# Two self attentions in one stream of units, with another opening and another end

## The edit

Both self attentions become one list. Chunk units now cover 256 queries (84 units in place of 72, at most two key tiles each), and `weave` puts them between the differential units as soon as their projections are done. The projections go in halves ("part", then the unit itself) after every unit by a quota, all through bank 7; chunk values accumulate in bank 6; all scores use pairs p0 and p1. VectorE empties five of six of these projections instead of two of three. x, mem and w_mq arrive transposed from the host and all weights packed so that a partition's part is contiguous, so the transposes `xtr`, `mtr` and `wqt` and their evictions are gone; the first weights and x arrive in quarters. In the MLP VectorE multiplies relu's output by the PSUM tile instead of by itself. The last layer norm takes its mean from the add's accumulator and its variance from a `Square` on ScalarE; for tiles 0 to 11 the rest is on VectorE, for 12 to 14 on VectorE, ScalarE and GpSimd; tile 15 stays as it was.

```diff
 # the stream: one list of units, made when the program is built
-CHUNK_UNITS = [("c", G, hp, kts) for G in range(NG) for hp in range(4) for kts in chunk_steps(G)]
-ATT = DIFF_UNITS + CHUNK_UNITS
+def chunk_steps(g):
+    if g == 0:
+        return [(0, 1)]
+    if g == 1:
+        return [(3, 0), (2, 1)]
+    return [(2 * g - 2, 2 * g - 3), (2 * g, 2 * g - 1), (2 * g + 1, 2 * g - 4)]
+CHUNK_UNITS = [("c", g, hp, kts) for G in range(NG) for hp in range(4) for g in (2 * G, 2 * G + 1)
+               for kts in chunk_steps(g)]
+def fill_order():
+    groups = []
+    for G in range(NG):
+        units = [("vb", t) for t in range(max(3, 4 * G), 4 * G + 4)] + [("qk", c, G) for c in range(8, 16)]
+        groups.append([x for u in units for x in (("part", u), u)])
+    memory = [("km", i) for i in range(4)] + [("vt", i) for i in range(4)]
+    last = [x for u in memory for x in (("part", u), u)]
+    last += [("kp", h, i) ...] + [("vp", half, h, mt) ...]
+    return groups, last
+def weave():
...
+        can = bool(chunk) and ready_at.get(chunk[0][1] // 2, 10 ** 6) + 5 <= n
+        owed += max(0, len(chunk) - 6) / max(1, len(chunk) + len(diff) - 6) if can else 0
+        if can and (not diff or owed >= 1.2 or (closed and owed >= 0.2)):
+            items.append(chunk.pop(0))
...
+        if groups:
+            quota += 1.0 if len(groups) == 4 else 0.8 if len(groups) == 3 else 0.5
+        else:
+            quota += 0.56 if last and last[0][0] not in ("kp", "vp") else 0.75
...
+ATT, FILLS = weave()
 # attention_order: scores run ahead of the values
+    for m in range(len(ATT) + 1):
+        if m + 2 < len(ATT):
+            o.append(("A", m + 2))
+        if m:
+            values(m - 1)
 # psum_plan
-        elif k == "A" and it[1] < N_DIFF:
+        elif k == "A":
             take(it, f"p{it[1] % 2}")
         elif k == "V":
             if opens(it[1]):
-                take(group_of(it[1]), "p2")
-        elif k in ("A", "ct") or (k == "dt" and chunk_turn[0]):
-            take(it, ("p0", "p1", "p3")[chunk_turn[0] % 3])
+                take(group_of(it[1]), "p2" if ATT[it[1]][0] == "d" else "b6")
+        elif k == "part":
+            take(it[1], "b7")
...
-                slot = f"b{6 + turn[0] % 2}"
+                slot = "b7"
 # opening: x, mem, w_mq come transposed and all weights packed, [128, 4096] to a piece
-    o = [("ang",), ("lam", 0), ("wld", 0)] + [("xld", t) for t in range(4)] + [("wld", 1)]
-    o += [("xld", t) for t in range(4, 8)] + [("wld", 2)]
+    o = [("ang",), ("sin",), ("lam", 0)]
+    o += [("ld", s, j) for j in range(4) for s in ("w0", "x0")]
+    o += [("ld", s, j) for s in ("w1", "x1") for j in range(4)] + [("ld", "w2", 0), ("xld", 2), ("xld", 3)]
+    o += [("va", t) for t in range(4)] + [("qk", c, 0) for c in range(4)] + [("rot", c, 0) for c in range(4)]
...
+            def quad(items, arrays):       # four projections, a quarter of the inputs at a time
+                banks = [claim(u) for u in items]
+                for j in range(4):
+                    for s in arrays:
+                        e.wait_ge(s_part[s][j], 16)
+                    for u, b in zip(items, banks):
+                        for q in (2 * j, 2 * j + 1):
+                            i = e.matmul(PS[b], lhs, rhs, start=q == 0, stop=q == KC - 1)
...
-                if k == "xtr":
-                    e.wait_ge(s_xb[t % 8], 16 * (t // 8 + 1))
-                    b = claim(it)
-                    done(transposes(b, [xb[t % 8][:, c * 128:(c + 1) * 128] for c in range(KC)]), it)
...
-                elif k == "mtr":
-                    done(transposes(b, [MB[:, it[1], c * 128:(c + 1) * 128] for c in range(KC)]), it)
...
-                elif k == "wqt":
-                    done(transposes(b, [w[:, r, (d % 4) * 128:(d % 4 + 1) * 128] for r in range(KC)]), it)
 # who empties the projections of the stream
-            emptied_by[it] = "act" if n % 3 == 2 else "dve"
+            emptied_by[it] = "act" if n % 6 == 5 else "dve"
 # MLP, ScalarE and VectorE
-                    empties(e.activation(rl[n % 2].rearrange("p (t n) -> p t n", t=2), pspair(b), AF.Relu), it)
+                    e.activation(rl[n % 2].rearrange("p (t n) -> p t n", t=2), pspair(b), AF.Relu).then_inc(s_relu, 1)
-                    e.tensor_tensor(HID[G][:, 2 * jj:2 * jj + 2, :], r2, r2, ALU.mult).then_inc(s_sq, 1)
+                    empties(e.tensor_tensor(HID[G][:, 2 * jj:2 * jj + 2, :], r2, pspair(b), ALU.mult), it)
 # last layer norm
-NORM3 = ["d" if t % 2 == 0 else "p" for t in range(12)] + ["p", "d", "p", "v"]
+FINAL3 = ["v"] * 12 + ["p", "p", "p", "v"]
 # ScalarE, tiles 0 to 14
+                        step(e.activation(junk, X[t], AF.Square, bias=nmr[:, 2, t:t + 1], accum_out=dev3[:, t:t + 1]))
+                        step(e.activation(r1, dev3[:, t:t + 1], AF.Ln, scale=1.0 / D, bias=epsc))
+                    if FINAL3[t] == "p":
+                        e.activation(xg[t % 3], xg[t % 3], AF.Identity, scale=r1).then_inc(s_xn[2], 1)
 # VectorE, tiles 0 to 14 (no bn_stats)
+                        i = e.scalar_tensor_tensor(x2, x2, 1.0, pspair(b), ALU.mult, ALU.add, accum_out=sum3[:, t:t + 1])
+                        e.tensor_scalar(nm, sum3[:, t:t + 1], -1.0 / D, None, ALU.mult).then_inc(s_mean, 1)
+                        e.scalar_tensor_tensor(xg[t % 3], X[t], nm, GB[2][:, 0, :], ALU.add, ALU.mult).then_inc(s_gam, 1)
+                elif k == "l3" and it[1] < NT - 1 and FINAL3[it[1]] == "v":
+                    e.scalar_tensor_tensor(X[t], xg[t % 3], rstd[:, 2, t:t + 1], GB[2][:, 1, :], ALU.mult,
+                                           ALU.add).then_inc(s_fin[t], 1)
 # GpSimd, tiles 12 to 14
+                    e.tensor_tensor(X[t], xg[t % 3], GB[2][:, 1, :], ALU.add).then_inc(s_fin[t], 1)
```

More of the change, by code:

```diff
@@ new lines, in weave @@
+def weave():
+    groups, last = fill_order()
+    diff, chunk = list(DIFF_UNITS), list(CHUNK_UNITS)
+    items, slots, ready_at = [], [], {}
+    owed, quota = 0.0, 0.0
+    closed = False
+    while diff or chunk:
+        n = len(items)
+        can = bool(chunk) and ready_at.get(chunk[0][1] // 2, 10 ** 6) + 5 <= n
+        owed += max(0, len(chunk) - 6) / max(1, len(chunk) + len(diff) - 6) if can else 0
+        if can and (not diff or owed >= 1.2 or (closed and owed >= 0.2)):
+            items.append(chunk.pop(0))
+            owed -= 1
+            closed = False
+        else:
+            u = diff.pop(0)
+            closed = not diff or diff[0][1:3] != u[1:3]
+            items.append(u)
+        slot = []
+        if groups:
+            quota += 1.0 if len(groups) == 4 else 0.8 if len(groups) == 3 else 0.5
+        else:
+            quota += 0.56 if last and last[0][0] not in ("kp", "vp") else 0.75
+        while quota >= 1 and (groups or last):
+            quota -= 1
+            slot.append(groups[0].pop(0) if groups else last.pop(0))
+            if groups and not groups[0]:
+                ready_at[NG - len(groups)] = n
+                groups.pop(0)
+        slots.append(slot)
+    slots[-1] += last
+    return items, slots
@@ L62, in segments @@
+ATT, FILLS = weave()
+DIFF_AT = [m for m, u in enumerate(ATT) if u[0] == "d"]
+CHUNK_AT = [m for m, u in enumerate(ATT) if u[0] == "c"]
 def segments(m):
@@ L123, in heads, with whole @@
         return out
[L125 to L150, removed]
+    o += heads(0, 1) + heads(1, 0) + heads(1, 1)
+    o += heads(0, 2, [("va", t) for t in range(8, 12)]) + heads(0, 3, [("va", t) for t in range(12, 16)])
+    o += heads(1, 2) + heads(1, 3)
+    return o + [("vb", 0)] + [("rot",) + u for u in turned] + [("vb", 1), ("vb", 2)]
 def attention_order():
-    fills = fill_order()
     o = [("A", 0), ("A", 1)]
     later = {}
+    half = []
+    def whole():
+        if half:
+            o.append(half.pop())
     def values(m):
         o.append(("V", m))
-        if m == 96:
+        if m == 10:
             o.append(("bt",))
@@ L165, in values @@
                 long = DIFF_SEQ[DIFF_SEQ.index(g) - 1]
-                apart = (1, 2, 2, 3, 4, 6, 7) if g != DIFF_SEQ[-1] else (1, 3, 4, 6, 9, 11, 12)
-                for n, unit in zip(apart, (("sq", long), ("sq", g), ("rs", long, g), ("nm", long), ("nm", g), ("dt", long),
-                                           ("dt", g))):
+                for n, unit in zip((1, 2, 5, 7, 8, 12, 13), (("sq", long), ("sq", g), ("rs", long, g), ("nm", long), ("nm", g),
+                                                            ("dt", long), ("dt", g))):
                     later.setdefault(m + n, []).append(unit)
[L170 to L191, removed]
+            if kind == "c" and g % 2 == 1:
+                later.setdefault(m + 2, []).append(("ct", g // 2, h))
+        for unit in later.pop(m, []):
+            if unit[0] in ("dt", "ct"):
+                whole()
+            o.append(unit)
+        for unit in FILLS[m]:
+            if unit[0] == "part":
+                o.append(unit)
```

(100 more changed lines are left out.)

322 lines of the change are left out of this document (141 added, 181 removed).

## What the kernel has to compute

```python
# x [8, 2048, 1024], mem [8, 256, 1024]; one layer; matmuls in the kernel are bf16
h = x @ w_in                                  # [1024, 3072]: qa, ka, va, qb, kb, vb (512 columns each)
ya = diff_attention(rope(qa), rope(ka), va)   # 4 heads, 2 score maps of dim 64 each, values 128;
                                              # causal by chunks of 64; softmax0 - lam * softmax1; rms_norm
yb = chunk_rel_attention(qb, kb, vb)          # 8 heads, dim 64: own chunk of 64 and the 8 before, relative bias
x = LN(alpha * x + concat(ya, yb) @ w_o)
x = LN(alpha * x + memory_cross_attention(x, mem))   # 4 heads of 256, 256 memory tokens
x = LN(alpha * x + square(relu(x @ w_up)) @ w_down)  # 4096 wide
```

## The kernel as it stood

| | |
|---|---|
| median of 3 runs | 1139.91 us (1138.61 to 1299.53) |
| profiled execution: its own time | 1139.86 us |
| profiled execution: span of its slowest core (core 4) | 1138.3 us |
| mean granted TensorE clock, core 4 | 0.966 of full speed |
| TensorE busy in the span | 1031.0 us (91%) |
| VectorE, ScalarE, GpSimd busy | 581.2, 500.4, 348.6 us |

### One profiled run, no edit

One profiled execution on the slowest core, in us unless ns is written; L12 is line 12 of the kernel. 1 busy time (PEld: TensorE's weight loads), 2 busy tenths in 40 slices (PEclk: granted clock), 3 DMA queues, 4 the chain that ended last, 5 costly groups with the idle time before them and its releaser, 6 DMA issues.

```text
span 1138.3 us, 19274 instructions; the slowest of 8 cores (1131.0 to 1138.3 us)
## 1 busy us (share of the span) xinstructions
PE 1031.0 (91%) x6814; PEld 530.5 (47%) x6912; DVE 581.2 (51%) x874; ACT 500.4 (44%) x622; POOL 348.6 (31%) x284
## 2 busy tenths in 40 slices
PE   2899998999978677799999899999999999999994
PEld 1444455555755344444444444444444444444441
DVE  3244433434455766575565465933333333335897
ACT  1544455566657678646385857300320031013342
POOL 3244401202130300016539684920000000001686
PEclk9999999999989778799999999999999999999997
DMA  9902602020764930200004203041350225020122
GB/s 133 224 12 38 112 1 38 2 39 1 108 89 66 217 119 2 90 24 1 1 1 75 37 1 75 1 74 23 52 74 1 39 36 75 1 37 19 75 94 111
DMA packets 40812, 63.07 MB, mean 55 GB/s; under 512 B 2320, under 2 KB 28176, under 8 KB 40720
## 3 DMA queue, kind: packets, MB, share of 16 engines
q0 software_dynamic: 31760, 38.28, 22.6%
q1 hardware_dynamic: 8960, 23.56, 6.0%
HBM read 89.62 MB, written 8.39 MB: 86 GB/s over the span
## 4 chain that ended last, share of the span: by engine, by line
PE 77%; DVE 9%; issue 6%; ACT 5%; DMA 1%; POOL 1%; DVEq 0%; ACTq 0%; POOLq 0%
PE psall L760 59%; PE psall L848 6%; PE psall L819 3%; PE psall L966 2%; PE psall L827 2%; PE psall L860 2%; DMA arena<-x 1%; PE psall L766 1%; ACT arena L1087 1%; DVE arena L1413 1%; DVE psall L1310 1%; DVE arena L1335 1%; PE psall L934 1%; DVE arena L1220 1%; DVE arena L1388 1%
## 5 line engine op out<-in xcount | busy, mean ns | idle before, releaser
L760 PE MATMUL psall<-arena 128*128 128x512 bf16 (+1 forms) x3491 | 768.0, 375 | 24.6 <-ACT arena L1042 5.6
L760 PEld LDWEIGHTS psall<-arena 128*128 128x128 bf16 x3584 | 347.3, 98 | 413.1 <-issue 31.5
L1120 ACT ACTIVATE arena<-psall 128x1024 f32<-128x1024 f32 x64 | 65.1, 1022 | 300.7 <-PE psall L760 300.2
L1388 DVE TENSOR_TENSOR arena<-arena 128x1024 bf16<-128x1024 f32 x64 | 108.4, 1706 | 109.5 <-ACT arena L1120 109.1
L1057 ACT ACTIVATE arena<-psall 128x1024 bf16<-128x1024 f32 (+1 forms) x144 | 132.7, 975 | 65.7 <-PE psall L819 65.5
L673 POOL TENSOR_TENSOR arena<-arena 128x1024 f32<-128x1024 f32 x32 | 82.2, 2570 | 90.7 <-ACT arena L1092 90.7
L1413 DVE TENSOR_TENSOR arena<-arena,psall 128x1024 f32<-128x1024 f32 x47 | 57.3, 1219 | 71.5 <-PE psall L760 71.4
L848 PE MATMUL psall<-arena 128*128 128x129 bf16 x1088 | 77.6, 222 | 10.6 <-DVE arena L1211 9.2
L675 POOL TENSOR_TENSOR arena<-arena 128x1024 f32<-128x1024 f32 x32 | 80.0, 2501 | 4.6
L1062 ACT ACTIVATE arena<-psall 128x1024 bf16<-128x1024 f32 (+1 forms) x72 | 70.0, 1000 | 23.8 <-DVE psall L1310 23.6
L848 PEld LDWEIGHTS psall<-arena 128*128 128x128 bf16 x1088 | 64.4, 99 | 30.7 <-issue 28.4
(11 more groups left out here) (117 smaller groups left out, 841.9 us busy)
## 6 DMA issues: line engine op xcount, KB each, us to landing
arena<-x SPq DMA_DIRECT2D x4, 2048.0 KB, 10.9
arena<-w_up POOLq DMA_DIRECT2D x8, 1024.0 KB, 12.4
arena<-w_down POOLq DMA_DIRECT2D x8, 1024.0 KB, 10.0
out<-arena SPq DMA_DIRECT2D x15, 512.0 KB, 2.7
arena<-w_in POOLq DMA_DIRECT2D x6, 1024.0 KB, 13.5
arena<-x POOLq DMA_DIRECT2D x16, 256.0 KB, 19.8
arena<-lnp SPq DMA_DIRECT2D x3, 1024.0 KB, 7.0
arena<-arena SPq DMA_DIRECT2D x32, 64.0 KB, 5.6
```

Source lines behind the costliest of these rows:

```text
L760: i = e.matmul(out, lhs, rhs, start=n == 0, stop=n == len(pairs) - 1)
L1120: empties(e.activation(rl[n % 2].rearrange("p (t n) -> p t n", t=2), pspair(b), AF.Relu), it)
L1388: e.tensor_tensor(HID[G][:, 2 * jj:2 * jj + 2, :], r2, r2, ALU.mult).then_inc(s_sq, 1)
```

## A guess before measuring

TensorE was taken to bound the kernel, busy 1031.0 of 1138.3 us. Opening 12, transposes 19, attention idle time 30, clock 20 and end 4 sum to 85 us, so 1055 us, 8 times in 10 between 1035 and 1082.

## Timing with the edit

The edit cost 2.0% of the run time.

The changed kernel takes 1162.2 us (median of 4 runs, 1161.75 to 1162.63). The ratio to the kernel before is 1.0201, 95% interval [1.0177, 1.0226]: it is 2% slower. Times and ratios from here on are those of undisturbed runs; single executions of the same kernels in a slower state, of up to 1300 us, are left out. The profiled execution's slowest core is core 1, span 1160.2 us, mean granted clock 0.969.

What follows compares the result with a forecast made beforehand.

Steps and rivals of the forecast that it cites:

- the opening: Start of the kernel: with quarters of x and weights TensorE starts near 8 us instead of waiting 19.6; gain 12 us.
- the attention term: Self attentions, 150 to 500 us: even spreading leaves 20 us idle of some 50; gains 30 us idle time, 20 clock.
- The clock: Self attentions: low clock stretches TensorE's busy time by about 22 us; even work gives 20 us back.
- all transposes: 208 of 336 transposes go (128 of x, 16 of mem, 64 of w_mq): 19 us of TensorE's work on the path.
- Memory transposes, MLP and end: mem and w_mq transposes within the 19 us; MLP's cheaper square off the path; fewer passes behind the last matmul, 4 us.
- The way to the other side: Attention stream: 84 chunk units each stall TensorE about 1.3 us, clock near 0.8; about 1165 us; slower given 0.02.

## Afterwards

### Why the prediction was wrong

The prediction was 1055 us (1035 to 1082) from a sum of 85 us of gains. Measured were 1162.2 us: 22 us slower where 85 us faster was forecast. Of the 107 us between the two, about 89 lie between the first score and the first output projection, and about 18 in the opening.

**The main cause.** In the woven stream one PSUM bank serves every projection, every memory product and every transpose of an attention output, and TensorE walks its list in order. Whenever VectorE or ScalarE is late to empty that bank, everything behind stands still: 40.5 us of idle time before the users of the bank, 0.6 us with the old stream put back. With a second bank, freed by letting the differential accumulators overlap (their values are then wrong, the instructions the same), the kernel took 1129.5 us instead of 1162.2 (ratios to the kernel before 0.989 and 1.020), a gain of 33 to 36 us, and the idle time before those users fell to 7.2 us. That turns the loss against the kernel before into a gain of 1%. It does not bring back the forecast: the rest of the miss is the next point.

**The step that failed** is the attention term: "I leave 20 us idle. That gives 30 us of idle time and 20 of clock." The stretch from the first score to the first output projection was to shrink by 50 us (and by some 7 more for 80 of the transposes) and grew by 31.8 (349.0 to 380.8 us). TensorE stood idle 66.4 us there, not 20, and no woven kernel that was run came below 47 us on its slowest core: with the second bank it was 47.1, with the second bank and pairs 55.1, chiefly scores waiting for Exp. The prediction saw the single bank and the two score pairs and put no price of their own on them. It also took TensorE's fullness from one row, 39.5 of 40 us; over 150 to 300 us it was busy 142.7 of 150. It reasoned with totals (300 us of TensorE, 230 each of ScalarE and VectorE), and neither of the two is full: they are busy 221 and 179 us of 381. But an engine that is half idle on the average can still be late by 1 to 3 us at the moment that counts.

**TensorE's own work was not the same work.** The sum took TensorE's busy time as fixed by its matmuls. Two differential units and a projection with nothing waiting took 3.28 us in pairs (scores of two units, then values of two) and 3.50 us one by one. What costs is going over to scores and back: scores use tiles of 64 rows, all else of 128, and each way costs about 0.1 us, while values followed by a projection cost nothing extra. The lists hold 225 groups of scores in the woven stream and 140 before. An estimate: 85 more, at 0.2 us there and back, are 17 us; TensorE is busy 14 us longer than in the kernel before and 20 us longer than with the old stream put back (314.4 against 294.3 us). This is the second cause, and how much of it reaches the kernel's time depends on the first: walking the woven list in pairs (113 groups of scores) took 12 us off the busy time, yet the kernel became 5.5 us slower with one bank; with two banks it took off 14.4 us and the kernel gained 6.7.

**The clock** was to give back 20 us. It rose from 0.91 to 0.94 over the stream; in lost time (length times what is missing to full speed, by the unrounded 0.912 and 0.939) that is 31 against 23 us, so 8 us came back. The stretches of 0.69 and 0.80 between 380 and 460 us rose to 0.96 and 0.83, but the front of the stream, at full clock before, fell to 0.93 to 0.96 between 180 and 300 us, where TensorE is now busy 80 to 91% of the time and no longer 93 to 99%. With two banks the clock is 0.96.

**The opening** was to give 12 us, and the 128 transposes of x about 12 of the 19 us for all transposes. Together the first score comes 6.0 us earlier. TensorE starts at 10.6 instead of 19.3 us, but the loads of both kernels fill the DMA engines for the first 60 us (10.4 and 10.5 MB), so the early start is mostly waiting: 22 us of idle time up to the first score against 25 before. The 96 matmuls that run in quarters take 277 ns each (26.6 us by 96) where the later ones of that width take 220 (658.7 us by 3000); the granted clock of the first 60 us is 0.94 (1.00 before). The transposes removed there had filled time in which data was still on its way. This was read from the traces and not isolated by a run.

**Memory transposes, MLP and end** came out near the forecast. With the old stream and all the rest of the change the kernel took 1117.3 us, ratio 0.9823 [0.9809, 0.9838]: 10 us in the stream with its 80 transposes gone, 3 us behind the last matmul (4 were forecast), 5 in the opening and 2 each in the MLP, for which nothing was forecast, and in the cross attention.

**The way to the other side** that the prediction named came to 1165 us, but by another mechanism: every chunk unit stalling 1.3 us on bias and Exp, with a clock near 0.8. Chunk scores and values waited 6.1 us for Exp in all, and the clock was 0.94. That its number lies 3 us from the measured time is luck.

**Open:** two banks and pairs together took 1122.8 us against 1117.3 us with the old stream, but the ratios to the kernel before, run beside each, are 0.983 and 0.982 and their intervals overlap, so a remaining loss is not shown. What is shown is that weaving gained nothing: the stretch was 340.3 us long against 338.6, far from the 300 us of the forecast. In the two-bank kernel in pairs scores wait over 31 us for Exp; whether a third score pair would remove that was not tried. Nor was the smaller chunk unit (84 of 256 queries in place of 72 of 512), or VectorE's larger share of the evictions, run apart from the weaving.

### What to carry to other kernels

When work is spread evenly over a stream, count buffers per use, not only busy time per engine: each tile that TensorE claims in order needs a second bank if its reader can be late by more than the work in between. Weaving finer also multiplies the changes between tiles of different height on TensorE; price them from several undisturbed rounds of the trace before trusting that the same matmuls take the same time, as one round can hide a wait of 0.2 us that no list shows. And test pairs of causes together: here walking the units in pairs cost 5.5 us or gained 6.7 us, depending on whether the bank was still in the way.

### What the runs showed of the hardware

Going over between tiles of 64 rows and tiles of 128 rows costs TensorE about 0.1 us each way, even when nothing is waited for. From start to start at full clock, in the medians of the rounds without a wait, eight score matmuls of 256 columns on 64 rows took 0.54 us back to back and 0.65 us in two groups of four. Eight projection matmuls took 1.82 us back to back and 1.92 us in two halves, each with scores behind. Sixteen value matmuls with a projection behind, both on 128 rows, took 0.92 us back to back and 0.93 us in two groups. Eight value matmuls took 0.46 us with a projection behind and 0.56 with scores behind. The Trainium skill, "TensorEngine Tiling (Array Packing)", section "Key Properties", says that a change of tiling mode drains TensorE. The trace agrees: the added time stands where the height of the tile changes, and a change of unit without it cost 0.01 us.

TensorE's granted clock did not follow the idle time alone: in the stream it was 0.94 with 66.4 us idle (the change) and 0.96 with 47.1 us (second bank), yet 0.91 with 44.3 us when the old stream was put back. What else sets it stays open.
